# A gated recurrence: moving the sum of a head's squares into a later projection, and keeping slices of the output weights aside

**Profile.** The page is one execution under the profiler, slowest core; times in us unless marked ns, Lnnn a source line. Parts: engine busy times, 40 slices in busy tenths (PEclk is TensorE's granted clock), DMA queues, the critical chain, the costliest instruction groups (busy, mean ns, idle before and its releaser), DMA issues.

```text
span 2443.1 us, 29800 instructions
## 1 busy us (share of the span) xinstructions
PE 2304.7 (94%) x10216; PEld 1833.8 (75%) x10216; DVE 1231.1 (50%) x1876; ACT 858.6 (35%) x1074; POOL 895.8 (37%) x189
## 2 busy tenths in 40 slices
PE   6999998599999999999999999999788899999998
PEld 5888776477788887778777888887566678788887
DVE  3999347625431336887866232245555532332333
ACT  4332356423322224554444122224444432221223
POOL 2444333353443434333324444344211114334342
PEclk9999999899999999999999999999899999999999
DMA  3232312123223232212113222322211112222322
GB/s 127 88 102 88 102 44 62 52 86 103 96 86 103 87 102 86 69 52 59 58 39 97 96 93 86 103 86 73 61 31 34 34 34 87 93 96 88 101 86 103
DMA packets 232936, 193.86 MB, mean 79 GB/s; under 512 B 18224, under 2 KB 228656, under 8 KB 232880
## 3 DMA queue, kind: packets, MB, share of 16 engines
q1 hardware_dynamic: 232016, 191.92, 24.8%
q10 hardware_dynamic: 864, 1.21, 0.2%
HBM read 191.01 MB, written 2.10 MB: 79 GB/s over the span
## 4 chain that ended last, share of the span: by engine, by line
issue 46%; PE 37%; POOL 11%; DVE 4%; ACT 1%; POOLq 0%; DMA 0%; ACTq 0%; DVEq 0%; SPq 0%
POOL w_lo L537 11%; PE ps L1468 9%; PE ps L1469 8%; PE ps L1470 8%; PE ps L1501 2%; PE ps L1502 2%; PE ps L1503 2%; PE ps L1842 1%; DVE QR L1397 1%; PE ps L1822 1%; PE ps L1823 1%; PE ps L1832 1%; DVE small L1408 1%; ACT w_hi L558 0%; DVE ps L1406 0%
## 5 line engine op out<-in xcount | busy, mean ns | idle before, releaser
L537 POOL TENSOR_TENSOR w_lo<-raw,w_hi 128x2048 fp32r<-128x2048 f32 x184 | 893.7, 4858 | 1519.0 <-ACT w_hi L558 1519.0
L558 ACT ACTIVATE w_hi<-raw 128x2048 fp32r<-128x2048 f32 x184 | 351.2, 1909 | 545.3 <-PE ps L1470 296.6
L1468 PE MATMUL ps<-XH,w_hi 128*128 128x512 f32 x1128 | 449.1, 398 | 3.4 <-DVE XL L357 3.4
L1470 PE MATMUL ps<-XH,w_lo 128*128 128x512 f32 x1128 | 446.4, 396 | 0.0
L1469 PE MATMUL ps<-XL,w_hi 128*128 128x512 f32 x1128 | 446.3, 396 | 0.0
L1468 PEld LDWEIGHTS ps<-XH,w_hi 128*128 128x128 f32 x1128 | 211.8, 188 | 57.0 <-DVE XL L357 4.2
L1469 PEld LDWEIGHTS ps<-XL,w_hi 128*128 128x128 f32 x1128 | 211.9, 188 | 52.8 <-issue 1.4
L1470 PEld LDWEIGHTS ps<-XH,w_lo 128*128 128x128 f32 x1128 | 211.9, 188 | 52.0
L1148 DVE TENSOR_TENSOR X<-X,ps 128x512 f32 x72 | 49.5, 688 | 339.8 <-PE ps L1470 176.8
L1501 PE MATMUL ps<-XH,w_hi 128*128 128x512 f32 x448 | 185.4, 414 | 11.6 <-DVE XL L332 10.2
L1134 DVE SCALAR_TENSOR_TENSOR tmp<-ps,rst 128x512 f32<-128x512 f32 x96 | 66.3, 690 | 250.6 <-PE ps L1470 233.8
(11 more groups left out here) (325 smaller groups left out, 3545.4 us busy)
## 6 DMA issues: line engine op xcount, KB each, us to landing
raw<-in_mlp_w_down SPq DMA_DIRECT2D x68, 512.0 KB, 4.2
raw<-in_w SPq DMA_DIRECT2D x64, 512.0 KB, 4.1
raw<-in_mlp_w_up SPq DMA_DIRECT2D x64, 512.0 KB, 4.5
raw<-in_w_in SPq DMA_DIRECT2D x56, 512.0 KB, 4.4
raw<-in_mla_w_o SPq DMA_DIRECT2D x16, 512.0 KB, 4.7
raw<-in_w_b_out SPq DMA_DIRECT2D x16, 384.0 KB, 3.9
raw<-in_w_a_out SPq DMA_DIRECT2D x8, 512.0 KB, 4.2
raw<-in_w_o SPq DMA_DIRECT2D x8, 512.0 KB, 3.8
```

What stands on the lines that cost most here:

```text
L537: pool.tensor_tensor(w_lo[:, s], raw[:, s], w_hi[:, s].bitcast(F32), ALU.subtract)\
L558: act.activation(w_hi[:, s], raw[:, s], ACT.Copy).then_inc(hi_done, 1)
L1468: pe.matmul(dst, his[k], xh[k], start=start and k == 0, stop=False)
L1470: mm = pe.matmul(dst, los[k], xh[k], start=False, stop=stop and k == n - 1)
```

**Timings so far.**

- time, median of 3 runs: 2446.74 us (2444.91 to 2452.53)
- profiled execution: 2444.89 us, span 2443.1 us
- TensorE busy: 2304.7 us (94%)
- VectorE busy: 1231.1 us (50%)
- ScalarE busy: 858.6 us (35%)
- GpSimd busy: 895.8 us (37%)
- split on ScalarE (L558), mean of one: 1909 ns
- split on GpSimd (L537), mean of one: 4858 ns

**Task.**

```python
def hgrn2_mixer(xn, w_q, w_f, w_i, w_g, g_norm, w_o, lb):
    q = jax.nn.silu((xn @ w_q).astype(f32))
    forget = lb + (1.0 - lb) * jax.nn.sigmoid((xn @ w_f).astype(f32))
    log_f = jnp.log(forget)
    k = 1.0 - forget
    v = (xn @ w_i).astype(f32)
    ...
    def step(state, inp):
        qc, kc, vc, gc = inp
        b = jnp.cumsum(gc, axis=2)
        o_inter = jnp.einsum('bhtd,bhdv->bhtv', qc * jnp.exp(b), state)
        diff = b[:, :, :, None, :] - b[:, :, None, :, :]
        decay = jnp.exp(jnp.where(causal[:, :, None], diff, -jnp.inf))
        scores = jnp.einsum('bhtd,bhsd,bhtsd->bhts', qc, kc, decay)
        o_intra = jnp.einsum('bhts,bhsv->bhtv', scores, vc)
        ...
    o = rmsnorm(o, g_norm)
    gate = jax.nn.silu((xn @ w_g).astype(f32)).reshape(bsz, seq, HGRN_HEADS, HGRN_DV)
    o = (o * gate).reshape(bsz, seq, D_MODEL).astype(xn.dtype)
    return o @ w_o
```

**Change tried.** The squares of a head are taken on ScalarE ahead of the split that stood before them. The matmul that sums them is issued by the next head, after two of the eight slices of the projection for the head after it. The matmuls of a level wait for that level's operands alone, where one wait for all fourteen stood ahead of the first. For the last head, the eighth slices of the first two output chunks are copied into free columns of `XH` (`h_kept`), so that both slots count as used before the last head's output exists; the third chunk goes to banks 4 and 5 and the fourth to banks 6 and 7, and the two kept slices close banks 0 to 3 between them. Cut to its core:

```diff
-            def sum_act(st, chunks, n, gain, off=0, xh=XH):
+            def sum_act(st, chunks, n, gain, off=0, xh=XH, begun=0):
 
                 m = n[2:]
                 per = KD // chunks
                 for k in range(KD):
-                    if k % per == 0:
+                    if k % per == 0 and k // per >= begun:
                         split_hi(FIRST[st] + k // per + 2, k // per % 2)
...
+            def square_out(h):
+                act.wait_ge(s_("h_o"), h + 1)
+                act.activation(tmp[:, 0], ps[:, 6], ACT.Square).then_inc(s_("h_sq"), 1)
+
+            def decays_act(h, n, between=None):
...
+                if between is not None:
+                    between()
                 split_hi(2 * h + c + 3, 1)
...
-                    decays_act(h + 1, 1 - n)
-                act.wait_ge(s_("h_o"), h + 1)
-                act.activation(tmp[:, 0], ps[:, 6], ACT.Square).then_inc(s_("h_sq"), 1)
+                    decays_act(h + 1, 1 - n, lambda: square_out(h))
+                else:
+                    act.preload_act_table_set(LN_EXP)
+                    split_hi(FIRST["hwo"] + 2, 0)
+                    square_out(h)
                 act.wait_ge(s_("h_mean"), h + 1)
...
-            sum_act("hwo", 4, "n_mlp1", "mlp_norm_2")
+            split_hi(FIRST["hwo"] + 3, 1)
+            sum_act("hwo", 4, "n_mlp1", "mlp_norm_2", begun=2)
...
+                    if closed is not None and k < 4:
+                        dve.wait_ge(*closed(k))
+                    else:
+                        dve.wait_ge(halves, half_at(c + k // 2, k % 2) if per == 2 else half_at(c + k))
+                    dve.tensor_tensor(X[:, k], X[:, k], ps[:, banks[k]], ALU.add).then_inc(xs, 1)
...
+            for s in range(2):
+                dve.wait_ge(lo_done, FIRST["hwo"] + s + 3)
+                for half, w in enumerate((w_hi, w_lo)):
+                    dve.tensor_copy(XH[:, 6 + s, half * 256:half * 256 + 256], w[:, s, 7 * 256:8 * 256])\
+                        .then_inc(s_("h_kept"), 1)
             head_dve(7, 1, more=False)
...
-            sum_scaled("hwo", 2, (s_("ho_done"), HEADS_H), "n_mlp1", "mlp_norm_2")
+            sum_scaled("hwo", 2, (s_("ho_done"), HEADS_H), "n_mlp1", "mlp_norm_2", banks=range(KD),
+                       closed=lambda k: (s_("h_closed"), k + 1))
...
-            def gates_pe(h):
+            def gates_pe(h, ks=range(KD)):
 
                 chunk_in(2 * h + c)
-                pair(0, 0, XH, XL, lambda k: at("n_hg", "lo", k + 1))
+                pair(0, 0, XH, XL, lambda k: at("n_hg", "lo", k + 1), ks)
...
+            def out_slices(n, bank, ks):
+
+                chunk_in(c_o + n)
+                last = ks[-1] == (6 if n < 2 else 7)
+                if last and n < 2:
+                    pe.wait_ge(s_("h_kept"), 2 * n + 2)
+                h = [w8(w_hi, n % 2, j) for j in range(2)]
+                l = [w8(w_lo, n % 2, j) for j in range(2)]
+                for k in ks:
+                    pe.wait_ge(s_("ho_done"), k + 1)
+                    for j in range(2):
+                        mm = product(ps[:, bank + j], [h[j][k]], [l[j][k]], [OH[:, k]], [OL[:, k]],
+                                     start=k == 0, stop=k == KD - 1)
+                        if last and k == ks[-1]:
+                            mm.then_inc(halves, 1)
+
+            def out_closed(n, bank):
+
+                pe.wait_ge(s_("ho_done"), KD)
+                for j in range(2):
+                    h, l = [XH[:, 6 + n, half * 256 + j * P:half * 256 + j * P + P] for half in range(2)]
+                    product(ps[:, bank + j], [h], [l], [OH[:, 7]], [OL[:, 7]], start=False).then_inc(s_("h_closed"), 1)
...
-            def head_pe(h, n, more=True):
+            def mean_out(h):
+
+                pe.wait_ge(s_("h_sq"), h + 1)
+                pe.matmul(ps[:, 7], ones[:], tmp[:, 0], start=True, stop=True).then_inc(s_("h_mean"), 1)
+
+            def head_pe(h, n, more=True, first=False):
                 pe.wait_ge(s_("h_q0"), h + 1)
                 pe.wait_ge(s_("h_f0"), h + 1)
                 if more:
-                    gates_pe(h + 1)
+                    gates_pe(h + 1, range(2))
                 else:
-                    first_out(range(7))
+                    out_slices(0, 0, range(2))
+                if not first:
+                    mean_out(h - 1)
+                if more:
+                    gates_pe(h + 1, range(2, KD))
+                else:
+                    out_slices(0, 0, range(2, 6))
                 turn_values(h)
                 pe.wait_ge(s_("h_t1"), h + 1)
-                pe.wait_ge(s_("h_qk"), 14 * h + 14)
+                pe.wait_ge(s_("h_kd"), h + 1)
...
+                    pe.wait_ge(s_("h_qk"), 14 * h + 2 * l + 2)
                     for b in range(TB):
...
-                    second_out(range(2))
+                    out_slices(0, 0, range(6, 7))
+                    out_slices(1, 2, range(2))
...
-                    second_out(range(3, 4))
-                pe.wait_ge(s_("h_sq"), h + 1)
-                pe.matmul(ps[:, 7], ones[:], tmp[:, 0], start=True, stop=True).then_inc(s_("h_mean"), 1)
-                if not more:
-                    second_out(range(4, 7))
-                    first_out(range(7, KD))
-                    second_out(range(7, KD))
+                    out_slices(1, 2, range(3, 4))
+                    mean_out(h)
+                    out_slices(1, 2, range(4, 7))
+                    out_slices(2, 4, range(7))
+                    for n_ in range(2):
+                        out_closed(n_, 2 * n_)
+                    out_slices(2, 4, range(7, KD))
...
+            head_pe(0, 0, first=True)
             with pe.Fori(0, HEADS_H // 2 - 1) as i:
                 for n in range(2):
-                    head_pe(2 * i + n, n)
-            head_pe(6, 0)
+                    head_pe(2 * i + n + 1, 1 - n)
             head_pe(7, 1, more=False)
 
-            for j in range(2):
-                chunk_in(c_o + 2 + j)
-                pe.wait_ge(*at("hwo", "x", 4 + 2 * j + 2))
-                half8(j, 0, 2 * j, OH, OL)
-                half8(j, 1, 2 * j + 1, OH, OL)
+            out_slices(3, 6, range(KD))
```

More of the change, by code:

```diff
@@ L735, in _ @@
             act.activation(small[:, 88:96], small[:, 80:88], ACT.Sigmoid).then_inc(s_("lb_done"), 1)
-            split_hi(FIRST["hg"] + 2, 0)
             act.preload_act_table_set(LN_EXP)
             for n in range(2):
+                if n == 1:
+                    split_hi(FIRST["hg"] + 2, 0)
                 act.wait_ge(s_("f_sums"), n + 1)
@@ L759, in out_gate_act @@
                 act.activation(HSG[:, 1], HGATE[:, n], ACT.Sigmoid).then_inc(s_("hg_sg"), 1)
-            def decays_act(h, n):
+            def square_out(h):
+                act.wait_ge(s_("h_o"), h + 1)
+                act.activation(tmp[:, 0], ps[:, 6], ACT.Square).then_inc(s_("h_sq"), 1)
+            def decays_act(h, n, between=None):
                 act.preload_act_table_set(LN_EXP)
@@ L1106, in _, with residual @@
                     dve.tensor_tensor(ML[:, t], M[:, t], MH[:, t].bitcast(F32), ALU.subtract).then_inc(s_("ml_done"), 1)
-            def residual(n, c, per, banks_free, m, after):
+            def residual(n, c, per, banks_free, m, after, banks=(0, 1, 2, 3) * 2, closed=None):
                 xs = sig(n, "x")
@@ L1113, in residual @@
                 for k in range(KD):
-                    dve.wait_ge(halves, half_at(c + k // 2, k % 2) if per == 2 else half_at(c + k))
-                    dve.tensor_tensor(X[:, k], X[:, k], ps[:, k % 4], ALU.add).then_inc(xs, 1)
+                    if closed is not None and k < 4:
[3 more added lines that the diff above has]
+                    dve.tensor_tensor(X[:, k], X[:, k], ps[:, banks[k]], ALU.add).then_inc(xs, 1)
                     if k:
@@ L1156, in mlp_dve, with sum_scaled @@
                 after(KD - 1)
-            def sum_scaled(st, per, banks_free, n, gain, off=0, xh=XH, xl=XL):
+            def sum_scaled(st, per, banks_free, n, gain, off=0, xh=XH, xl=XL, **how):
                 m = n[2:]
@@ L1166, in after @@
                     square_dve(dve, n, k)
-                residual(st, FIRST[st], per, banks_free, m, after)
+                residual(st, FIRST[st], per, banks_free, m, after, **how)
                 dve.wait_ge(*at(n, "inv", 1))
@@ L1681, in head_pe @@
                     mm.then_inc(s_("h_g"), 1)
-                pe.wait_ge(s_("h_kd"), h + 1)
                 pe.wait_ge(s_("h_ms"), h + 1)
@@ L1700, in head_pe @@
                 else:
-                    second_out(range(2, 3))
+                    out_slices(1, 2, range(2, 3))
                 pe.wait_ge(s_("h_g_free"), 8 * h + 8)
```

**Outcome.** The edit hardly moved the run time (-0.21%).

The changed kernel takes 2445.58 us (median of 20 runs, 2439.83 to 2447.43); the kernel before takes 2451.21 us over as many runs beside it. The ratio is 0.9979 with a 95% interval of 0.9972 to 0.9985: faster by some 5 us. Forecast were 34 us.

What follows compares the result with a forecast made beforehand. The prediction took TensorE to set the pace in the recurrence, with VectorE close behind. Its terms, 22 + 3 + 9 = 34 us off 2446.7, gave 2413 us, range 2402 to 2426.

Steps and rivals of the forecast that it cites:

- The wait goes: In the recurrence, TensorE's wait for a head's squares from ScalarE disappears: 7 x 2.36 = 16.5 us.
- With it up to 13 us of clock: In the heads, an uninterrupted TensorE regains matmul time lost at the lower granted clock: up to 7 x 1.9 = 13 us.
- VectorE is close behind: In the heads, VectorE becomes the limit once TensorE is some 4 us quicker; gain 3.2 us per head, 22 us in all.
- The finer level waits cover the 3.0 us of the first head: At the first head's levels, waiting for each level's operands alone removes TensorE's one wait of 3.0 us.
- 9 us at the last head: Last head: the 5.2 us GpSimd wait, the 2.3 us last-output wait and part of the clock loss go: 9 us.
- The case in which the kernel ends slower: In the heads, the later mean delays normalization; TensorE waits 3.5 us instead of 2.36 per head: some 2455 us, chance 0.03.
- the two other terms: The forecast's gains outside the 22 us of the heads: 3 us at the first head's levels, 9 us at the last head.

**Why the prediction was wrong.**

**The main cause.** TensorE's savings in the heads were real, but they let it reach the level matmuls 1.14 to 1.24 us before VectorE had freed their PSUM banks (2.7 us in the first head). Behind that new wait the granted clock fell to 0.5, its lower level of 1.2 GHz, in four of the six middle heads and in the first and the last. A head at full clock took 34.85 us, one with a fall of up to 10 us 38 to 39.5 us, where a head had taken 37.7 us before (the sixth middle head has less to do, and took 35.2 us with a fall). With nothing changed but six 512-column matmuls moved into the wait, the clock stayed full over the middle heads and the kernel took 2429.1 us instead of 2445.6; with one split of weights moved so that VectorE was there in time, it took 2421.4. The falls were no matter of the one profiled execution: the mean granted clock of the whole kernel was 0.970 to 0.975 in twenty executions of the changed kernel, and 0.976 to 0.978 in the four with those matmuls moved into the wait.

**"The wait goes": right.** The 16.5 us for the squares went, as did 3.0 us in the first head, 5.2 us for GpSimd and 2.3 us for the last output.

**"With it up to 13 us of clock": wrong, and the step that failed.** The forecast took the clock's loss to belong to the wait for the squares and to end with it, so that up to 1.9 us in each of seven heads came back. In the kernel before, six of the seven waits brought the clock down, at 1.7 us each, so 10 us were there to gain. But the loss in the stage went up from 15.4 to 23.9 us while the waits went down from 27.1 to 12.7 us. The old wait of 2.5 us had 512-column matmuls right behind it, and the clock was low for some 3.4 us (stretches of 1 us, added up). The new wait of 1.2 us stands between the 64-column matmuls of the levels, and where the clock fell it was low for 6.8 to 10.2 us, until the projection behind the levels had run for 1.4 to 4 us. That the small matmuls make the difference is not shown by itself: in the kernel before, a wait of 3.0 us ahead of the small matmuls of the first head cost no more than 3.4 us of low clock. A page of the Trainium skill has the pattern: "TensorE: Matmul & The Clock Gate", section "A second HAM failure mode: psum-queue depth-cycling", says that a kernel in which TensorE often idles briefly between groups of matmuls, as it cycles through PSUM, loses throughput because its clock swings between the two levels. The trace agrees for four of the six middle heads, in one of them with 1.15 us at a PSUM bank and a granted clock of 0.87 over the head; in the other two the clock stayed at 1.00 behind such a wait.

**"VectorE is close behind": right in kind, wrong in place.** The forecast took 3.2 us off each head and expected TensorE to wait for the normalization. It waited for that once, 1.8 us. It waited for the first level copies instead, which stand in VectorE's order behind the normalization and the next head's gates. Where the clock stayed full a head became 2.9 us shorter, near the 3.2 us; the six middle heads together went from 226.2 to 220.4 us, 1 us per head, and 1.4 us of the sum is a slice that only moved into the last head. VectorE was late because its pass over X, between two SBUF operands, stood still while GpSimd split weights: 5.10 us, and 0.75 us once the split was moved behind the head's output, when the kernel took 2421.4 us with heads of 33.5 us. The Trainium skill, "SBUF — State Buffer", section "Who interferes with whom", says that a VectorE instruction with two SBUF inputs contends with a GpSimd instruction that reads SBUF, that the ports they share are an exclusive lock, and that issue order decides who blocks. The trace agrees for the pass, 5.10 us beside 0.75 us; but nine small multiplications of VectorE with two SBUF inputs, started after the split had been issued, took 0.42 us each as ever, and the split took 7.67 us beside 4.56. So VectorE was no hard limit, and 3.2 us per head were to be had: a head took 34.5 us with the wait filled and 33.5 us with the split moved, 3.2 and 4.2 us less than before.

**"The finer level waits cover the 3.0 us of the first head": wrong.** TensorE started the levels earlier and waited 2.7 us two levels on, with the clock low for some 10 us behind it; the first head went from 40.13 to 41.05 us.

**"9 us at the last head": right by itself.** With that part alone the kernel took 2436.5 us beside 2449.8, a ratio of 0.9959 (0.9942 to 0.9975), or 10 us, 6 to 14 by the interval. Within the whole change the last stretch, from the last head's transposes to the MLP, shrank by 0.9 us only (54.90 to 53.96), because it took over that slice of 1.4 us, and got new waits, 1.8 and 1.2 us, and 6.8 us of low clock.

**The sum.** 34 us were forecast and 5 us came. As an estimate, with no loss to the clock the stage of the changed kernel would be 23.9 us shorter, 315.6 us, which is 29.7 us below before: the rest of the sum was some 4 us too high. The case in which the kernel ends slower, with TensorE waiting 3.5 us per head for a later normalization, did not come; its 2455 us also left out the 12 us of the two other terms, with which it adds up to 2443.

**What to carry to other kernels.**

When a wait of TensorE is taken out, ask where it arrives next, and which matmuls run there. Here waits of 1.14 to 1.24 us among small matmuls cost 3.4 to 5.1 us of clock each time that it fell, and waits of 2.2 to 2.6 us ahead of 512-column ones 1.7 us. So place independent large matmuls where the small ones have to wait, or make the engine they wait for early. Where VectorE and GpSimd both read SBUF, try GpSimd's long passes in a stretch in which VectorE reads PSUM: put there, the split took 4.56 us instead of 7.67 and VectorE's pass 0.75 instead of 5.10.

**What was not expected.**

- A wait of 1.15 to 1.2 us was enough for the clock to fall, but not every time: in two of the six middle heads of the changed kernel (1.17 and 1.19 us) it stayed at 1.00. With the sum of the squares put back in its own head, heads of 39.95 and 38.41 us stood behind waits of some 0.6 us in the levels, and a third head with such a wait kept the clock. With six matmuls moved into the wait, five waits of about 0.5 us left it full. What decides in the single case these runs do not show.
- A wait of 1.63 us at the end of the first head of the kernel before, ahead of 512-column matmuls, left the clock at full; six later ones of 2.15 to 2.58 us at the same place brought it down every time. With only the part for the last head changed, two such waits of 2.53 and 2.18 us left it at full, and four of 2.54 us brought it down; the wait of 3.0 us ahead of the small matmuls of the first head, with 3.4 us of low clock behind it in the kernel before, had 17 us behind it there.
- Moving one 1.9 us split per head on ScalarE by some 8 us, and GpSimd's split with it, was worth 24.2 us of the kernel's time by the medians, 17.6 us of the stage in the profiled executions.
